# Two chained transformer blocks on one core: order of splits, outputs and turns at the stage seams, and a sum of squares added on VectorE

### What is the reference?

```python
h = rms_norm(x, norm_in)
proj = h @ w_in
dq, dk, dv, dgate, cq, ckv, kr, mgate, g_diff, g_mla = split(proj)
o_diff = rms_norm(causal_multimap_attention(rope(dq), rope(dk), dv, [1, -lam]), subln) * silu(dgate)
cq, ckv = rms_norm(cq), rms_norm(ckv)            # kr: 64 columns, rope, shared by all heads
o_mla = causal_attention([q_nope, rope(q_rope)], [k_nope, rope(kr)], mv) * silu(mgate)
merged = sigmoid(g_diff) * (o_diff @ w_proj_diff) + sigmoid(g_mla) * (o_mla @ w_proj_mla)
x = rms_norm(x + merged @ w_out, norm_final)
# second block
z = rms_norm(x, norm_mix_pre) @ w_in_first
attn = rms_norm(dilated_attention(q, k, v), attn_out_gain)    # a sum of squares over 512 columns
rw = rwkv7(token_shift(z[..., 1536:]), ...)
x = x + rms_norm(concat(attn, rw) @ w_out, norm_mix_post)
x = x + rms_norm(square(relu(rms_norm(x, norm_ffn_pre) @ w_ffn_up)) @ w_ffn_down, norm_ffn_post)
```

### Which lines change?

- Differential attention: VectorE's low part of a unit pumped at step s now stands in step s + 1, behind that step's output (the scaling that frees the only output bank), where it stood at the end of step s.
- The turn of the last query tile (q, 7) now stands behind the first key tile's matmuls, and ScalarE's copy of it likewise.
- The turn of the rotary key's tile t - 1 stood behind tile t of the `ckv` products; now tile t - 2 stands there, and the last two stand behind the first two tiles of the next slab.
- At the end of the first block's output product, two weight units are pumped instead of four, and VectorE adds the last tile to x ahead of the low parts.
- SyncE issues the loads of the units pumped at dilated steps 0 and 1 ahead of its wait for the last key product, where they stood behind it and two gathers (`vp`).
- The four squared parts of the dilated attention's output are added on VectorE (three 128x1024 additions), so that TensorE sums over one of them with 8 matmuls, where it had 32.

```diff
@@ -548,10 +548,10 @@
                     free[b] = [emptied]
                 yield
 
-        def pe_tokens(pe, key, n, t, us, waits, last, emptied, later=()):
+        def pe_tokens(pe, key, n, t, us, waits, last, emptied, later=(), units=4):
             for _ in pe_tokens_steps(pe, key, n, t, us, waits, last, emptied, later):
                 pass
-            W.pump(key, times=4 if last else 1)
+            W.pump(key, times=units if last else 1)
 
         def pe_half(pe, key, unit, m, s_, last, waits=()):
 
@@ -779,6 +779,8 @@
                     q = s - 4
                     wait_all(dve, [pv_done[name, q], inv_sum[name, q]])
                     output(q, *unit(name, q), Bk[at(name, "o", q)], stat((name, "r", q), 2))
+                if name == "diff" and s:
+                    W.lo(dve, (name, s - 1))
                 if s < n:
                     N = keys_of(name, s)
                     mn = stat((name, "mn", s), 2)
@@ -814,7 +816,7 @@
                     q = s - 3
                     wait_all(dve, [pv_done[name, q], inv_sum[name, q]])
                     output(q, *unit(name, q), Bk[at(name, "o", q)], stat((name, "r", q), 2))
-                if s < n + 3:
+                if name != "diff":
                     W.lo(dve, (name, s))
 
 
@@ -965,14 +967,12 @@
                 pe_tokens(pe, ("q", t), 512, t, us, [t_lo["h", t, 0]], t == 7, rot_sin["q", t], [t_lo["h", t, 4]])
                 if t:
                     turn_rope(("q", t - 1), rot_qk[0], t - 1)
-            turn_rope(("q", 7), rot_qk[0], 7)
             allb.ids, allb.i = list(range(8)), -1
             free[6] = free[7] = [ms_sum["h", 7]]
             us = W.take4(pe, "k")
             for t in range(8):
                 pe_tokens(pe, ("k", t), 512, t, us, [], t == 7, rot_sin["k", t])
-                if t:
-                    turn_rope(("k", t - 1), rot_qk[0], t - 1)
+                turn_rope(*((("k", t - 1), rot_qk[0], t - 1) if t else (("q", 7), rot_qk[0], 7)))
             us = W.take4(pe, "v")
             for t in range(8):
                 pe_tokens(pe, ("v", t), 512, t, us, [], t == 7, out_act["v", t])
@@ -1039,8 +1039,8 @@
 
             for t in range(8):
                 pe_tokens(pe, ("ckv", t), 320, t, us, [], t == 7, rot_sin["kr", t])
-                if t:
-                    turn_kr(t - 1)
+                if t > 1:
+                    turn_kr(t - 2)
 
             def turn_low(name, t):
                 src, m, mark = (cqr, 3, lr_scaled) if name == "lq" else (ckr, 2, lr_pool)
@@ -1051,8 +1051,8 @@
                 for t in range(8):
                     key = ("g", 1, kind, t)
                     pe_tokens(pe, key, 512, t, us, [], t == 7, out_act[key])
-                    if kind == 0 and t == 0:
-                        turn_kr(7)
+                    if kind == 0 and t < 2:
+                        turn_kr(6 + t)
                     elif 3 <= t < 7:
                         for k in range(2):
                             turn_low("lk" if kind else "lq", 2 * t - 6 + k)
@@ -1146,7 +1146,7 @@
             for c in range(2):
                 us = W.take4(pe, ("out", c))
                 for t in range(8):
-                    pe_tokens(pe, ("out", c, t), 512, t, us, [], t == 7, out_dve["out", c, t])
+                    pe_tokens(pe, ("out", c, t), 512, t, us, [], t == 7, out_dve["out", c, t], units=2 if c else 4)
                     if c == 1:
                         final_line()
 
@@ -1312,10 +1312,9 @@
             def mix_rows():
 
                 b = bank["mix", "ss"] = allb.next()
-                wait_all(pe, free[b] + [ms_sum["mixa", p] for p in range(4)] + [load["hsel"]])
+                wait_all(pe, free[b] + [ms_mean["mixa", "squares"], load["hsel"]])
                 for t in range(8):
-                    for p in range(4):
-                        m = pe.mm(Bk[b][:, 2 * t:2 * t + 2], mix_sq[p][:, 128 * t:128 * t + 128], hsel, p == 0, p == 3)
+                    m = pe.mm(Bk[b][:, 2 * t:2 * t + 2], mix_sq[0][:, 128 * t:128 * t + 128], hsel, True, True)
                 m.then_inc(*mm_done("mix", "ss"))
                 free[b] = [ms_mean["mixa", "sum"]]
                 yield
@@ -1621,7 +1620,6 @@
                 W.hi(act, ("q", t))
                 if t:
                     turn_out(("q", t - 1), qT3, t - 1, [scaled["h", 3]], -0.125)
-            turn_out(("q", 7), qT3, 7, scale=-0.125)
             act.wait_ge(*lam_dve["prod"])
             act.act(lamv[:, 2:4], lamv[:, 0:2], ACT.Exp).then_inc(*lam_exp("exp"))
             act.wait_ge(*scaled["h", 7])
@@ -1630,6 +1628,8 @@
                 W.hi(act, ("k", t))
                 if t:
                     turn_out(("k", t - 1), kT3, t - 1)
+                else:
+                    turn_out(("q", 7), qT3, 7, scale=-0.125)
             W.hi(act, "v")
             for t in range(8):
                 W.hi(act, ("v", t))
@@ -1677,8 +1677,8 @@
                 act.act(ckr[:, t, :], Bk[at("ckv", t)][:, 0:256], ACT.Copy).then_inc(*out_act("ckv copy", t))
                 act.wait_ge(*out_act["ckv copy", t])
                 act.act(jsq[:, 0:256], Bk[at("ckv", t)][:, 0:256], ACT.Square, acc=stat("ssk", 8)[:, t:t + 1]).then_inc(*out_act("ckv", t))
-                if t:
-                    turn_kr(act, t - 1)
+                if t > 1:
+                    turn_kr(act, t - 2)
             W.hi(act, ("g", 1, 0))
             for name in ("ssq", "ssk"):
                 act.wait_ge(*lr_mean[name])
@@ -1689,8 +1689,8 @@
                 for t in range(8):
                     W.hi(act, ("g", 1, kind, t))
                     spill(("g", 1, kind, t), ACT.Copy)
-                    if kind == 0 and t == 0:
-                        turn_kr(act, 7)
+                    if kind == 0 and t < 2:
+                        turn_kr(act, 6 + t)
             for h in range(4):
                 for s_ in range(2):
                     W.hi(act, ("qn", h, s_))
@@ -2235,10 +2235,13 @@
             for c in range(2):
                 W.lo(dve, ("out", c))
                 for t in range(8):
-                    W.lo(dve, ("out", c, t))
+                    if (c, t) != (1, 7):
+                        W.lo(dve, ("out", c, t))
                     dst = X1[:, t, 512 * c:512 * c + 512]
                     wait_all(dve, [mm_done["out", c, t], load["x again", t // 2]])
                     dve.tt(dst, Bk[at("out", c, t)], dst, ALU.add).then_inc(*out_dve("out", c, t))
+                    if (c, t) == (1, 7):
+                        W.lo(dve, ("out", c, t))
                     if c == 1:
                         final_line()
             W.lo(dve, "v2")
@@ -2371,6 +2374,12 @@
             dve.ts(mu_less[0:96, 13:14], mu_c[0:96, 13:14], -1.0, ALU.mult, 1.0, ALU.add)
             dve.ts(ka_less, ka_c, -1.0, ALU.mult, 1.0, ALU.add).then_inc(*zero_dve("less"))
             dve.wait_ge(*zero_dve["less"])
+
+            for p in (0, 2):
+                wait_all(dve, [ms_sum["mixa", p], ms_sum["mixa", p + 1]])
+                dve.tt(mix_sq[p], mix_sq[p], mix_sq[p + 1], ALU.add).then_inc(*ms_mean("mixa", "pair", p))
+            wait_all(dve, [ms_mean["mixa", "pair", 2]])
+            dve.tt(mix_sq[0], mix_sq[0], mix_sq[2], ALU.add).then_inc(*ms_mean("mixa", "squares"))
             count = [0]
 
             def stream(key, cols, less, dst, waits=()):
@@ -2812,7 +2821,7 @@
             W.load_until(sp, ("v2", 7))
             wait_all(sp, [scaled["final", 7]])
             get("dil", MASK[:, 576:1024], a["c_dil"])
-            W.load_until(sp, ("k2", 3, 1))
+            W.load_until(sp, ("dil", 1))
             wait_all(sp, [mm_done["k2", 3, 1]] + [store["v2", t] for t in range(6)])
             for f in range(2):
                 get(("vp", f), VP[f], rowd[512 * f:512 * f + 4 * VP[f].shape[0], :].rearrange("(w r) d -> w r d", r=4))
```

### Where does the old version spend its time?

The page is one execution under the profiler, slowest core; times in us unless marked ns, Lnnn a source line. Parts: engine busy times, 40 slices in busy tenths (PEclk is TensorE's granted clock), DMA queues, the critical chain, the costliest instruction groups (busy, mean ns, idle before and its releaser), DMA issues.

```text
span 2555.2 us, 41682 instructions
## 1 busy us (share of the span) xinstructions
PE 2416.4 (95%) x18116; PEld 1908.4 (75%) x18116; DVE 1009.2 (39%) x1798; ACT 784.9 (31%) x1471; POOL 286.3 (11%) x313
## 2 busy tenths in 40 slices
PE   7899989999999999898999989989799999999998
PEld 6777668988466458785787878877678888888886
DVE  6224542121143234312524535663833434343444
ACT  4123442221233223313524524432522121212212
POOL 1200002120101020000000011220311010000003
PEclk9999999999999999998989989999899999999999
DMA  4110112122101432311011130003311111111103
GB/s 152 33 50 30 50 54 67 39 82 86 57 1 54 136 123 76 89 37 34 3 61 50 40 103 17 17 20 132 124 33 51 49 50 50 50 50 50 50 25 132
DMA packets 113529, 153.53 MB, mean 60 GB/s; under 512 B 13922, under 2 KB 74594, under 8 KB 113027
## 3 DMA queue, kind: packets, MB, share of 16 engines
q1 hardware_dynamic: 105570, 122.55, 15.2%
q0 software_dynamic: 7776, 28.32, 2.9%
HBM read 122.01 MB, written 28.84 MB: 59 GB/s over the span
## 4 chain that ended last, share of the span: by engine, by line
PE 86%; DVE 5%; ACT 3%; issue 3%; DMA 3%; POOL 1%; SPq 0%; DVEq 0%; ACTq 0%; POOLq 0%
PE PS L101 81%; PE PS L104 5%; DVE R L71 1%; DVE Wr L63 1%; ACT Wr L97 1%; DMA RAWS<-w_in 1%; DVE Ar L63 1%; DMA R<-x 1%; DVE W L63 1%; DMA RAWS<-w_in_first 1%; ACT C L97 0%; ACT PS L98 0%; DVE R L63 0%; POOL R L63 0%; ACT A L97 0%
## 5 line engine op out<-in xcount | busy, mean ns | idle before, releaser
L101 PE MATMUL PS<-Wr,Ar 128*128 128x512 f32 (+2 forms) x2976 | 701.8, 393 | 4.1 <-ACT C L97 2.1
L101 PEld LDWEIGHTS PS<-Wr,Ar 128*128 128x128 f32 x2976 | 553.7, 193 | 120.9 <-ACT C L97 9.5
L101 PE MATMUL PS<-Ar,Wr 128*128 128x512 f32 (+1 forms) x2592 | 611.3, 397 | 3.6 <-DVE Ar L63 3.6
L101 PEld LDWEIGHTS PS<-Ar,Wr 128*128 128x128 f32 (+1 forms) x2592 | 494.8, 192 | 110.5 <-DVE Ar L63 4.0
L101 PE MATMUL PS<-Wr,Rr 128*128 128x512 f32 x1536 | 350.6, 389 | 0.0
L63 DVE TENSOR_TENSOR Wr<-RAWS,Wr 128x1024 fp32r<-128x1024 f32 (+2 forms) x147 | 175.7, 1203 | 411.9 <-ACT Wr L97 410.7
L101 PEld LDWEIGHTS PS<-Wr,Rr 128*128 128x128 f32 x1536 | 288.4, 188 | 59.8
L97 ACT ACTIVATE Wr<-RAWS 128x1024 fp32r<-128x1024 f32 (+2 forms) x147 | 151.1, 1038 | 418.2 <-PE PS L101 348.9
L63 DVE TENSOR_TENSOR R<-PS,R 128x512 f32<-128x512 f32 x240 | 160.9, 688 | 136.0 <-PE PS L101 136.0
L97 ACT ACTIVATE R<-PS 128x512 f32<-128x512 f32 (+3 forms) x128 | 70.0, 556 | 401.7 <-PE PS L101 228.7
L101 PE MATMUL PS<-R 64*64 64x64 f32 (+12 forms) x2276 | 156.4, 334 | 21.4 <-DVE C L76 10.3
(11 more groups left out here) (137 smaller groups left out, 1988.0 us busy)
## 6 DMA issues: line engine op xcount, KB each, us to landing
RAWS<-w_in SPq DMA_DIRECT2D x35, 512.0 KB, 4.4
RAWS<-w_ffn_up SPq DMA_DIRECT2D x32, 512.0 KB, 4.0
RAWS<-w_ffn_down SPq DMA_DIRECT2D x32, 512.0 KB, 3.5
RAWS<-w_in_first SPq DMA_DIRECT2D x25, 512.0 KB, 4.1
weights_kept<-C POOLq DMA_DIRECT2D x32, 256.0 KB, 2.3
RAWS<-w_out SPq DMA_DIRECT2D x16, 512.0 KB, 5.1
C<-weights_kept SPq DMA_DIRECT2D x32, 256.0 KB, 2.6
x_kept<-R POOLq DMA_DIRECT2D x16, 512.0 KB, 2.9
```

The lines of the kernel that those rows point to most:

```text
L101: return self.e.matmul(out, l, r, start=start, stop=stop) if self.e else self.none
```

### How long did it take before?

| | before |
|---|---|
| median of 3 | 2557.53 us (2553.08 to 2558.63) |
| the profiled execution | 2557.01 us, its span 2555.2 us |
| TensorE matmuls busy | 2416.4 us (95% of the span), 18116 matmuls |
| VectorE busy | 1009.2 us (39%) |
| ScalarE busy | 784.9 us (31%) |
| GpSimd busy | 286.3 us (11%) |
| high part of a weight unit, ScalarE | 147 of them, 1038 ns each |
| low part of a weight unit, VectorE | 147 of them, 1203 ns each |
| chain that ended last | TensorE 86%, VectorE 5%, ScalarE 3%, DMA 3%, issue 3%, GpSimd 1% |
| mean granted TensorE clock | 0.969 of full speed |

### Faster or slower?

New time over old: 0.9772, so faster.

| | before | after |
|---|---|---|
| median | 2556.04 us (2553.08 to 2558.63) | 2495.89 us (2495.28 to 2503.15) |
| ratio | | 0.9772, 95% interval 0.9756 to 0.9788 |
| profiled span | 2555.2 us | 2493.5 us |
| mean granted TensorE clock | 0.969 | 0.980 |
| TensorE matmuls busy | 2416.4 us | 2392.1 us |

The kernel is 60 us faster, three times what was forecast (by the interval of the ratio, 54 to 62 us). The same instructions can be found in both timelines, so the distance between the two profiled executions can be followed from place to place. The start of the span is the zero of both. A seam is a place where one stage, or one slab of weights, gives way to the next.

The account below looks back on a forecast made before the run. The prediction took TensorE, 95% busy, to bound the kernel, so its waits at seams counted. Terms of 8, 6, 2, 3 and 3 us summed to about 22 us, 19 kept: 2538.5 us, range 2530 to 2549 us.

Parts of the forecast that it names:

- its mechanism for the seams: Between stages, TensorE stands still while VectorE first works through new weight units, then rotates, adds or masks what TensorE needs.
- the differential attention: Its outputs, for which the prediction had no rows, were given 3 us together with the query turn.
- the squares: Dilated attention's output: 24 matmuls fewer, each needing a 128x128 weight load of 147 ns, estimated at 3 us; added VectorE passes hidden.
- the output product: At its end, the last tile's addition starts some 2 us sooner and the chain to the next turn follows: 2 us.
- the query turn: Turn of the last query tile, without rows; given 3 us together with the outputs in the differential attention.
- the rotary key: Two turns' waits, 1.91 and 3.72 us, and about 3 us of slow matmuls would go: 8 us.
- the dilated attention: Second step's scores wait 8.18 us; with the unit loaded ahead, only its copy and subtraction remain: about 6 us go.
- thin stretches near 250 and 370 us: Places in the chain, cited for the query turn and differential attention outputs, which got 3 us together without rows.
- The 3 us kept back for waits that return elsewhere: Whole kernel: of a sum of about 22 us, 19 us were kept, since some waits return elsewhere, such as late weight units.
- the slower case at 2563 us: Differential attention's later low parts starve gate products, and squares' additions hold up the first stream's banks; slower had chance 0.03.

### Why was the prediction wrong?

The forecast was 2538.5 us, from 19 us of gain, with a range of 2530 to 2549 us; 2495.89 us and 60 us of gain were measured. Its direction held, and so did its mechanism for the seams, that TensorE stands there behind VectorE's weight splits. The sizes of three terms did not: the differential attention, the squares and the output product. For the squares the mechanism was incomplete too.

The main cause of the result is that TensorE's waits went or shrank at six places (the query turn, two seams in the differential attention, the rotary key, the end of the output product, the dilated attention), most of them with a stretch at the low clock behind them (a granted clock of 0.5, the level of 1.2 GHz). TensorE's idle time fell from 138.8 to 101.4 us, 37.4 of the 61.7 us between the two profiled executions. The other 24.3 us are busy time: 5.1 us are 48 matmul records fewer at the squares, and the rest, some 19 us, are matmuls that took longer before. Four parts were run alone: the low parts behind the outputs in the differential attention gave 14.8 us, the late turns 14.1 us, the squares on VectorE 12.3 us and two weight units instead of four at the output product 8.7 us. That is 49.9 us of the 58 us that the ratio of 0.9772 means. The early loads of the dilated attention and the place of the last addition were not run alone; the timelines (the same places compared in both profiled executions) put 6.0 and 2.8 us at them, 58.7 us in all. So the parts add up; with intervals of some 4 to 5 us either side on each, a small effect of one on another is not excluded.

1. The differential attention, given 3 us together with the query turn. It is the largest miss: the timelines show 14.3 us for the attention and 3.5 us for the turn, and the attention's part alone measured 14.8 us. The prediction named "thin stretches near 250 and 370 us" in the chain and priced them without reading them; this term, 3 us put without rows, is the step that failed. They were waits of 1.77, 3.65, 1.89 and 4.95 us on VectorE's output, four of those that bring TensorE's idle time in this attention from 17.5 to 7.1 us. Moving a 1.2 us subtraction gave so much because VectorE had not been subtracting but waiting, in its own order, up to 5.26 us for the high parts, with a ready 0.34 us output behind. The Trainium skill, "TensorE: Matmul & The Clock Gate", section "Architectural detail: the array is 16× 32×32, not 1× 128×128", calls ScalarE and VectorE strict first-in, first-out; the trace agrees, since the output, whose input was long there, started only when the low parts had ended.
2. The squares, 3 us forecast, 11.8 us in the timelines, 12.3 us with this part alone. The step that failed is "24 matmuls fewer, each needing a 128x128 weight load of 147 ns". Each of these float32 matmuls leaves two records in the trace, of 0.106 us at full clock, so 48 fewer are 5.1 us. And the fall of the clock was not in the sum at all: the row of 64 small records made the granted clock fall to 0.51 in the middle, though TensorE was recorded as busy all the time. With all 32 matmuls kept but put in four groups between large products, the kernel was 7.7 us faster (3.6 to 11.5), 6.4 us of it at that place: that much of the part is clock, not work. The three VectorE passes were hidden, as forecast: they ended at 1256 us, the 8 matmuls began at 1265 us.
3. The output product, 2 us forecast, 9.0 us in the timelines. The step that failed is that the last tile's addition "starts some 2 us sooner". Two us would be the lead if the product that ended just ahead of the addition, at 1040.6 us, were its tile's; it was the next stage's, and the tile had waited since 1032.4 us for an addition at 1042.60 us. Two units instead of four are worth 8.7 us alone: the fourth had still to be loaded, and VectorE stood 3.23 us in front of it, besides the two subtractions of 1.2 us each.
4. The rotary key, 8 us forecast, 10.1 us in the timelines: 5.6 us of waits as read, and 4.4 us of slow products where 3 us were put (the sum had 8 for 8.6).
5. The dilated attention, 6 us forecast and 6.0 us found: the wait fell from 8.18 to 1.90 us. Pricing what stays in front of it, a high and a low part, gave the right number. This part was not run alone.
6. The 3 us kept back for waits that return elsewhere, and the slower case at 2563 us through starved gate products, did not come about: the idle time in the differential attention fell, and the first stream behind the attention, whose banks the squares' additions could have held up, ran without a gap (72 records in 16.6 us, before and after). What came back is small: a wait of 0.93 us in the differential attention, where there was none. And at the query turn 3.07 us of waiting are left of 6.60 us, with a product of 8.65 us behind: the first key tile needs a bank that ScalarE's copy of a turned tile frees, and that copy stands behind the high part of a unit still being loaded.

How much the clock gave in all can be bounded from the other side too. The mean granted clock went from 0.969 of 2555.2 us to 0.980 of 2493.5 us, so the time not granted went from 79 to 50 us. So at most some 29 us of the 61.7 us are clock, since TensorE stood still in part of those stretches; this goes with the 19 us above. The views of the granted clock by stretch show it at the squares, first before, then after (columns: stretch, its length, busy us and instructions of TensorE matmuls, weight loads, VectorE, ScalarE and GpSimd, granted clock, DMA share, GB/s):

```profile
1310.10:1312.70 2.60, 2.60 (x25) 2.59 (x24) 0.75 (x1) 1.97 (x2) 0.00 (x0) 1.00 0.10 29
1312.70:1321.10 8.40, 8.40 (x43) 8.40 (x42) 0.00 (x0) 0.00 (x0) 0.00 (x0) 0.51 0.00 0
1321.10:1324.00 2.90, 2.90 (x8) 2.32 (x9) 0.55 (x3) 0.21 (x1) 0.00 (x0) 0.50 0.00 0
```

```profile
1265.20:1266.90 1.70, 1.70 (x18) 1.70 (x16) 0.75 (x1) 1.49 (x2) 0.00 (x0) 1.00 0.11 31
1266.90:1272.50 5.60, 5.60 (x27) 4.55 (x27) 0.56 (x3) 0.69 (x2) 0.00 (x0) 1.00 0.00 0
```

The Trainium skill, same page, section "HAM oscillation — how this bites in real kernels", has waits for data between bursts of matmuls let the clock fall, so that each next burst starts slow. The trace agrees at the output product's end: the product behind the 7.80 us wait took 7.35 us, and 5.74 us once the wait was 0.85 us.

What stays open: 1.5 us ahead of the output product's first turns, and 5.0 us behind the squares. The 1.5 us go with a lower granted clock in the kernel before (0.89 against 1.00 in the first 15 us of the output product, TensorE busy throughout in both; in the kernel with two units alone it was 0.81 there). Behind the squares the first 174.2 us, without a wait, take 172.6 us after, also at a slightly lower clock before (0.95 against 0.96). The rest of the 5.0 us is mostly in later waits of slightly different length: in the whole stretch TensorE stood still for 56.2 us before and 52.1 us after. No run was made for either, and why they differ is not shown.

### What carries over to other kernels?

An instruction in a list costs not its own length but the time until its input is there, and all that is ready behind it pays. So price a reorder by when the held output's input was ready and when it started, and check which product that input comes from. A wait of TensorE has a second price in the slow product behind it (1.6 us here, 7.35 against 5.74 us for 24 matmuls of 512 columns), and a long row of tiny matmuls can have the same price while the engine counts as busy: put them in small groups between large ones (16 records a group held here, 24 did not), or let another engine add up first. The thin stretches of the chain that have no rows yet are the first to be read, not the last to be guessed.

### What did the runs show of the hardware?

- A row of float32 matmuls of two columns lowered the granted clock although TensorE was busy without a break: records of 0.106 us became 0.21 us, and the 24 matmuls of 512 columns behind took 8.28 us instead of 5.75. Groups of 24 such records between large products still left a slow product of 7.35 us behind each; the seven groups of 16 of this sum left none (four in one kernel, one each in three others).
- A wait of about the same length had different ends: behind 1.91 us the rotary key's product took 5.31 us in the kernel before, behind 1.81 us it took 3.77 us in the kernel with the low parts moved alone. A single wait's second price is thus not fixed; it is read from the product behind it.
